# A two-layer decoder trunk: token-major retention norm, expert sums opened from the residual, and the last two expert groups added tile by tile

## The chip, the cores and the metric

One core of a Trainium2 chip runs the whole program. The metric is the device time of one execution in microseconds (us), the median of several. The engines are named as the profile names them: PE (TensorE), ACT (ScalarE), DVE (VectorE), POOL (GpSimd), SP (SyncE, which issues the DMAs).

## What is computed

256 tokens of 1024 channels go through two layers in float32. The parts that matter here:

```python
h = x @ w_in                                     # q, k, v, g, pool, lru and gate columns
o = (o_intra + o_cross)                          # retention, 4 heads of 128 channels
mu = o.mean(-1); var = square(o - mu).mean(-1)
o = (o - mu) * rsqrt(var + GN_EPS)               # norm over the 128 channels of a head
retention = silu(g) * o
conv = conv_b + sum_k shift(x_r, k) * conv_w[k]  # 4 taps, the RG-LRU branch
m = (gated sum of the three branches) @ w_out
x = layer_norm(ALPHA * x + m)
f = shared_expert(x) + sum over the 8 chosen of 64 experts
x = layer_norm(ALPHA * x + f)                    # the end of a layer
```

## The kernel before

The order of every engine's work is written out by hand, with semaphores between the engines. Channels lie on the partitions in the mixer; tokens lie on them (two tiles of 128, `x_tok[:, 0]` and `x_tok[:, 1]`) in the two layer norms and in the routing.

**Mixer.** The weights come in 72 pieces of 512 KB a layer, numbered 0 to 71, through a ring of four buffers. SP loads a piece (`piece`, L349), ACT rounds it to fp32r (`hi_part`, L855), and the rest is formed by POOL for even pieces and by DVE for odd ones (`lo_part`, L335). PE then runs 24 matmuls of 256 columns on each (L483 to L485). A chunk is two pieces. Pieces 0 to 11 are the pool and RG-LRU columns, 12 to 19 q and k, 20 to 23 v, 24 to 27 g, 28 to 63 the gates and branches, 64 to 71 `w_out`. On SP, one half of the first expert weights (`up_load(0, 0, 0)`, 2 MB into weight slot 0) stands behind piece 11 and ahead of piece 12. Between its pieces POOL forms the pooling sums (L1096 to L1114), in a fixed order: piece 10, L1099 to L1101, piece 12, L1103 to L1106, piece 14, piece 16. DVE does the convolution taps (L1276) and then the rotary step for q and k (L1298 to L1303, in a loop of two rounds). Both `hi_part` and the matmuls wait for the ring (`used`).

**Retention.** `mix_values` (L609, L610) writes channels by tokens. Mean and variance over channels are therefore matmuls with a table of 1/128: L632 for the mean, L649 for the variance, with the copies, squares and roots on ACT (L928, L935, L940, L962) and 128x512 subtractions, reciprocals and products on DVE (L1354, L1378 to L1384).

**Experts.** The 64 experts go in 16 groups of four (a "quad") per layer. A step is: the second matmul of the previous quad (`down_half`, L765), the first one of this quad (`up`, L755), the adds of the previous quad's results (`add`, L789: 16 matmuls of 512 columns into banks 0 to 3, bank `2t + half` for token tile t), the transposes (`turn`, L775 and L780) and the next gather (L737). ACT and DVE split each result into `y_hi` (L1013) and `y_lo` (L1549). The shared expert (`shared_down`, L721) starts the sums in banks 0 to 3.

**End of a layer.** The last step's adds, then the last `down_half`s with the last adds around them; DVE adds `ALPHA * x_tok` to each bank (L1598), takes statistics (L1602, L1235) and normalises both tiles (`norm`, L1240 to L1245). PE runs 31 dummy matmuls meanwhile (`warm`, L536, two instructions each) and goes back to the top of its layer loop, where `turn_x` (L546) transposes the new x. Every engine has such a layer loop. After the second layer SP stores the two tiles (L475).

## Time and profile before

| | us |
|---|---|
| runs | 1476.98, 1478.35, 1478.89 (median 1478.35) |
| the profiled execution | 1478.76 |
| its span, first to last instruction | 1476.9 |
| PE busy | 1455.2 |
| DVE busy | 612.6 |
| ACT busy | 426.0 |
| POOL busy | 277.1 |
| mean HBM traffic | 336 GB/s |

A matmul's duration in the trace runs on after the next has begun, so PE "busy" is not PE at its peak: the distance from one start to the next is its real cost. Idle time is shown in brackets with what ended it; a wait for several semaphores is put down to the one that came last.

### The profile page before, as it was taken

Reading aid. Unit: us, or ns where it says so; the run is one execution under the profiler, and the core shown is the slowest. Engines: PE = TensorE matmul, PEld = TensorE weight load, DVE = VectorE, ACT = ScalarE, POOL = GpSimd, SP = SyncE. Lnnn points to the kernel's source line nnn. Section 1 sums busy time; section 2 is a strip of 40 time slices with the busy share of each in tenths; the row PEclk is TensorE's granted clock in tenths of the full one; section 3 lists DMA queues with packets and bytes.
Section 4 is the critical chain, followed back from the end, with each engine's and each line's share of the span. In section 5 each row is a group of like instructions: output and inputs, shape, how many; then the busy total and the mean of one; then the engine's idle time right before and its main releaser. Section 6 shows DMA issues by size and latency. Waiting matters only on the chain.

```text
span 1476.9 us, 23074 instructions
## 1 busy us (share of the span) xinstructions
PE 1455.2 (99%) x8767; PEld 948.7 (64%) x8767; DVE 612.6 (41%) x933; ACT 426.0 (29%) x614; POOL 277.1 (19%) x214
## 2 busy tenths in 40 slices
PE   9999999999999999999999999999999999999998
PEld 8899997445544544454599999974454455445545
DVE  5877546222322232232458774462223222322324
ACT  4375552111211121112144754421112112111211
POOL 5753441000000000000066544310000000000000
PEclk9999999999999999999999999999999999999999
DMA  8666765899999999999575658558999999999993
GB/s 290 215 212 192 244 227 199 345 418 420 421 422 422 422 422 422 422 421 420 226 260 177 233 168 295 194 213 351 422 421 421 422 422 422 422 422 422 421 421 138
DMA packets 131640, 496.62 MB, mean 336 GB/s; under 512 B 6129, under 2 KB 74986, under 8 KB 81898
## 3 DMA queue, kind: packets, MB, share of 16 engines
q1 hardware_dynamic: 131544, 495.60, 85.4%
q8 instruction: 46, 0.75, 0.2%
q14 instruction: 32, 0.26, 0.1%
q10 hardware_dynamic: 18, 0.01, 0.0%
HBM read 494.53 MB, written 1.05 MB: 336 GB/s over the span
## 4 chain that ended last, share of the span: by engine, by line
PE 86%; issue 6%; DVE 3%; DMA 3%; POOL 1%; ACT 0%; SPq 0%; DVEq 0%; POOLq 0%; ACTq 0%
PE bank L755 29%; PE bank L765 14%; PE bank L789 8%; PE bank L737 7%; PE bank L483 7%; PE bank L485 7%; PE bank L484 7%; DMA raw<-in_w_in_dram 3%; PE bank L694 1%; PE bank L721 1%; PE bank L775 1%; PE bank L780 1%; POOL wlo L335 1%; PE bank L688 0%; PE bank L590 0%
## 5 line engine op out<-in xcount | busy, mean ns | idle before, releaser
L755 PE MATMUL bank<-weights,xg 128*64 128x512 f32 x2048 | 445.0, 593 | 0.0
L755 PEld LDWEIGHTS bank<-weights,xg 128*64 128x64 f32 x2048 | 147.0, 137 | 291.4 <-issue 291.2
L765 PE MATMUL bank<-weights,m_ht 128*64 128x512 f32 x1024 | 227.2, 596 | 0.7 <-ACT m_ht L1009 0.7
L483 PE MATMUL bank<-xs_hi,wlo 128*128 128x256 f32 x768 | 218.1, 284 | 6.7 <-POOL wlo L335 4.2
L484 PE MATMUL bank<-xs_lo,whi 128*128 128x256 f32 x768 | 214.4, 279 | 0.0
L485 PE MATMUL bank<-xs_hi,whi 128*128 128x256 f32 x768 | 214.2, 279 | 0.0
L335 POOL TENSOR_TENSOR wlo<-raw,whi 128x1024 fp32r<-128x1024 f32 x70 | 175.3, 2505 | 182.0 <-ACT whi L855 179.0
L855 ACT ACTIVATE whi<-raw 128x1024 fp32r<-128x1024 f32 x144 | 150.2, 1059 | 155.8 <-PE bank L485 81.8
L1146 POOL TENSOR_TENSOR pick_w<-pick,weight 128x224 f32<-128x224 f32 x64 | 34.6, 561 | 851.1 <-PE bank L780 834.4
L1554 DVE TENSOR_TENSOR m_t<-bank,m_sg 128x256 f32<-128x256 f32 x64 | 27.2, 425 | 356.3 <-ACT m_sg L1005 356.3
L1549 DVE SCALAR_TENSOR_TENSOR y_lo<-bank,slot_gate,y_hi 128x512 fp32r<-128x512 f32 x128 | 96.1, 751 | 166.8 <-ACT y_hi L1013 166.8
L335 DVE TENSOR_TENSOR wlo<-raw,whi 128x1024 fp32r<-128x1024 f32 x72 | 115.4, 1602 | 103.8 <-ACT whi L855 103.8
L765 PEld LDWEIGHTS bank<-weights,m_ht 128*64 128x64 f32 x1024 | 71.2, 137 | 131.4 <-issue 127.5
L483 PEld LDWEIGHTS bank<-xs_hi,wlo 128*128 128x128 f32 x768 | 145.8, 190 | 9.1 <-POOL wlo L335 4.6
L484 PEld LDWEIGHTS bank<-xs_lo,whi 128*128 128x128 f32 x768 | 146.2, 190 | 1.4 <-issue 1.4
L485 PEld LDWEIGHTS bank<-xs_hi,whi 128*128 128x128 f32 x768 | 145.9, 190 | 0.0
L1005 ACT ACTIVATE m_sg<-bank 128x256 f32<-128x256 f32 x64 | 24.5, 383 | 405.8 <-PE bank L755 405.8
L1013 ACT ACTIVATE y_hi<-bank,slot_gate 128x512 fp32r<-128x512 f32 x128 | 87.9, 687 | 145.7 <-PE bank L765 145.7
L737 PE MATMUL bank<-pick,xs_lo 128*128 128x224 f32 x512 | 118.6, 281 | 0.0
L737 PE MATMUL bank<-pick,xs_hi 128*128 128x224 f32 x512 | 115.9, 273 | 0.0
L789 PE MATMUL bank<-y_lo,pick_t 128*128 128x512 f32 x256 | 104.3, 407 | 0.0
L1540 DVE COPY xg<-bank 128x448 f32<-128x448 f32 x64 | 40.0, 625 | 150.0 <-PE bank L737 150.0
(247 smaller groups left out, 1759.0 us busy)
## 6 DMA issues: line engine op xcount, KB each, us to landing
weights<-in_exp_w_dram SPq DMA_DIRECT2D x192, 2048.0 KB, 18.5
raw<-in_w_in_dram SPq DMA_DIRECT2D x104, 512.0 KB, 4.8
raw<-in_w_branch_dram SPq DMA_DIRECT2D x24, 512.0 KB, 4.7
raw<-in_w_out_dram SPq DMA_DIRECT2D x16, 512.0 KB, 3.8
shw<-in_sh_w_dram SPq DMA_DIRECT2D x6, 1024.0 KB, 5.0
lnp<-in_ln_g_dram SPq DMA_DIRECT2D x4, 512.0 KB, 7.1
lnp<-in_ln_b_dram SPq DMA_DIRECT2D x4, 512.0 KB, 8.7
tab<-in_tables_dram SPq DMA_DIRECT2D x2, 766.0 KB, 8.1
```

The costliest lines, as they stand in the source:

```text
L335: vec.tensor_tensor(wlo[:, s], raw[:, s], whi[:, s].bitcast(F32), ALU.subtract).then_inc(which.sem, 1)
L483: nc.tensor.matmul(o, a_lo, b_hi, start=start, stop=False, skip_group_check=True)
L484: nc.tensor.matmul(o, a_hi, b_lo, start=False, stop=False, skip_group_check=True)
L485: return nc.tensor.matmul(o, a_hi, b_hi, start=False, stop=stop, skip_group_check=True)
L737: mm = nc.tensor.matmul(o, lhs, pick[:, t].rearrange("p e c -> p (e c)"), start=t == 0 and part == 0, stop=t == 1 and part == 1)
L755: mm = nc.tensor.matmul(bank[UP_BANK[X]][64 * e:64 * e + 64, :], xg[:, k, 2 * X + e], slots[n % SLOTS][:, :, e, k * FE:(k + 1) * FE], star ...
L765: mm = nc.tensor.matmul(bank[Y_BANK[i]][64 * e:64 * e + 64, :], m_ht[:, X, j, 64 * e:64 * e + 64], slots[n % SLOTS][:, X, e, j * D + half ...
L789: mm = nc.tensor.matmul(bank[2 * t + half][:, :], pick_t[:, X, t * P:(t + 1) * P], y[:, i], start=False, stop=False, skip_group_check=True)
L855: return nc.scalar.activation(o, i, ACT.Copy)
L1013: nc.scalar.activation(y_hi[:, i], bank[Y_BANK[i]][:, :], ACT.Copy, scale=slot_gate[:, i // 2:i // 2 + 1]).then_inc(y_hi_done, 1)
L1540: v_.tensor_copy(xg_rows(g), gathered_rows(g)).then_inc(xg_dve, 1)
L1549: v_.scalar_tensor_tensor(y_lo[:, i], bank[Y_BANK[i]][:, :], slot_gate[:, i // 2:i // 2 + 1], y_hi[:, i].bitcast(F32), ALU.mult, ALU.subtr ...
```

## The change

- `mix_values` swaps its operands and writes tokens by channels, so the norm over a head is `bn_stats` and `bn_aggr` on DVE along the free axis, one small root on ACT, and a `tensor_scalar` for each of the eight pieces of 128x128. Eight transposes on PE bring the result back, ahead of gate chunk 3. The mean and variance matmuls and their ACT and DVE steps go.
- ACT writes `ALPHA * x_tok` into banks 0 to 3 ahead of the shared expert (`open_sums`), and the sums start there; DVE's four additions at the layer's end go.
- The adds of the last two quads come by token tile: tile 0 first, tile 1 held back. The last quad's results therefore get buffers of their own (`y2_hi`, `y2_lo`, `pick_t2`) in weight slot 0. The final norm (`sum_norm`) goes tile by tile, straight from the banks.
- `up_load(0, 0, 0)` moves behind the v pieces on SP, since slot 0 is in use at the layer's end.
- ACT's layer loop and DVE's rotary loop are unrolled; the convolution's tap 3 moves behind the second rotary step; the dummy Sigmoid (L875) that loads a table at the top of a layer goes; piece 0 of the next layer is rounded ahead of tile 1's root; the dummy matmuls fall from 31 to 23.

```diff
-WARM_FIRST, WARM_BETWEEN, WARM_TURNED, WARM_SUM = 15, 2, 6, 31
+WARM_FIRST, WARM_BETWEEN, WARM_TURNED, WARM_SUM = 15, 2, 6, 23
...
-                up_load(0, 0, 0)
                 with sp.Fori(0, 2) as i:
                     for u in range(4):
                         piece(l, in_piece(l, Q0C + (u // 2) * CW + 2 * CW * i, u % 2), P_QK + u, 4, i)
                 for u in range(4):
                     piece(l, in_piece(l, V0C + (u // 2) * CW, u % 2), P_V + u)
+                up_load(0, 0, 0)
...
                 def mix_values(h):
-                    v, to = val[:, :, h * P:(h + 1) * P], bank[6 + h // 2][:, (h % 2) * S:(h % 2 + 1) * S]
-                    nc.tensor.matmul(to, v[:, 0], decayed[:, h % 2, 0:S], start=h % 2 == 0, stop=False, skip_group_check=True)
-                    return nc.tensor.matmul(to[:, P:S], v[:, 1], decayed[:, h % 2, S:S + P], start=False, stop=True, skip_group_check=True)
+                    v, d = val[:, :, h * P:(h + 1) * P], decayed[:, h % 2]
+                    to = [bank[6 + t][:, h * P:(h + 1) * P] for t in range(T)]
+                    nc.tensor.matmul(to[0], d[:, 0:P], v[:, 0], start=True, stop=True, skip_group_check=True)
+                    nc.tensor.matmul(to[1], d[:, P:S], v[:, 0], start=True, stop=False, skip_group_check=True)
+                    return nc.tensor.matmul(to[1], d[:, S:S + P], v[:, 1], start=False, stop=True, skip_group_check=True)
...
-                for pair in range(2):
-
-                    pe.wait_ge(o_sb.sem, o_sb(l, pair + 1))
-                    nc.tensor.matmul(bank[4 + pair][:, :], tb("mean"), ret[:, pair], start=True, stop=True).then_inc(mean_ps.sem, 1)
...
-                    if v < 2:
-
-                        pe.wait_ge(o_sq.sem, o_sq(l, v + 1))
-                        nc.tensor.matmul(bank[6 + v][:, :], tb("mean"), (tmp1, tmp2)[v][:], start=True, stop=True).then_inc(var_ps.sem, 1)
+                    if v == 2:
+
+                        pe.wait_ge(o_unit.sem, o_unit(l, 8))
+                        for h in range(H):
+                            for t in range(T):
+                                mm = nc.tensor.transpose(bank[4 + h // 2][:, (h % 2) * S + t * P:(h % 2) * S + (t + 1) * P], ret[:, t, h * P:(h + 1) * P], ident)
+                        mm.then_inc(o_turned.sem, 1)
...
                     for i in range(4):
-                        add(i)
+                        add(i, (0,) if last else range(T))
...
-                add(0)
+                second = dict(parts=(y2_lo, y2_hi), places=pick_t2)
+                add(0, (0,), **second)
                 down_half(11, 3)
+                pe.wait_ge(y_lo_done, 16 * b_last + 14)
+                add(1, (0,), **second)
+                pe.wait_ge(y_lo_done, 16 * b_last + 15)
+                add(2, (0,), **second)
+                add(0, (1,))
+                pe.wait_ge(y_lo_done, 16 * b_last + 16)
+                add(3, (0,), **second).then_inc(added[0], 1)
                 for i in range(1, 4):
-                    pe.wait_ge(y_lo_done, 16 * b_last + 13 + i)
-                    mm = add(i)
-                    if i > 1:
-                        mm.then_inc(added[i - 2], 1)
+                    add(i, (1,))
+                for i in range(4):
+                    mm = add(i, (1,), **second)
+                mm.then_inc(added[1], 1)
                 warm(WARM_SUM, ident, 4)
...
-            with act.Fori(0, DEPTH) as l:
+            for l in range(DEPTH):
...
+                def open_sums(t):
+                    for half in range(2):
+                        nc.scalar.activation(bank[2 * t + half][:, :], x_tok[:, t, half * 512:(half + 1) * 512], ACT.Copy, scale=ALPHA).then_inc(opened.sem, 1)
+
+                open_sums(0)
...
+                for t in range(T):
+                    act.wait_ge(ln.sem, ln(l, (15, 21)[t]))
+                    nc.scalar.activation(sd[:, t:t + 1], mv[:, t, 1:2], ACT.Sqrt, bias=eps[:, 0:1]).then_inc(ln_sd.sem, 1)
+                    if t == 0 and l + 1 < DEPTH:
+                        hi_part(l + 1, 0)
...
+            def sum_norm(l):
+
+                def spread(t, first):
+                    dve.wait_ge(added[t], l + 1)
+                    for half in range(2):
+                        v_.bn_stats(stats[:, t, half], bank[2 * t + half][:, :]).then_inc(ln.sem, 1)
+                    wait_alone(dve, ln, l, first + 2)
                     v_.bn_aggr(mv[:, t], stats[:, t, 0:2].rearrange("p a b -> p (a b)")).then_inc(ln.sem, 1)
+                    dve.wait_ge(ln.sem, ln(l, first + 3))
...
+                spread(0, 12)
+                centre(0)
+                scale(0, 16)
+                spread(1, 18)
+                centre(1)
+                scale(1, 22)
...
-                    for k in ((1,), (2, 3))[u]:
+                    for k in (1, 2)[u:u + 1]:
                         conv_tap(k)
...
+                        if u + 2 * i == 1:
+                            conv_tap(3)
```

`centre(t)` subtracts the mean and multiplies by the gain, half by half from the two banks; `scale(t)` takes the reciprocal of the root and does the last 128x1024 step. The first transposes of the next layer wait for tile 0 alone, as before.

## Rows read from the trace of the kernel before

**Rows 1.** The page, part 1: busy us, share of the span, instructions.

```profile
PE 1455.2 (99%) x8767; PEld 948.7 (64%) x8767; DVE 612.6 (41%) x933; ACT 426.0 (29%) x614; POOL 277.1 (19%) x214
```

**Rows 2.** PE's waits: waiting line, releaser, us in total, times, longest.

```profile
PE bank L483 <- POOL wlo L335: 4.2, 2, 2.2
```

**Rows 3.** Timeline of PE: start, us, instruction, idle before; layer 0, then layer 1.

```profile
61.48 0.28 PE L483 MATMUL bank<-xs_hi,wlo 128*128 128x256 f32 x1
...
778.53 0.28 PE L485 MATMUL bank<-xs_hi,whi 128*128 128x256 f32 x1
780.83 0.39 PE L483 MATMUL bank<-xs_hi,wlo 128*128 128x256 f32 x1 [2.02 <-POOL wlo L335]
...
791.88 0.39 PE L483 MATMUL bank<-xs_hi,wlo 128*128 128x256 f32 x1 [0.77 <-DVE wlo L335]
...
794.72 0.28 PE L483 MATMUL bank<-xs_hi,wlo 128*128 128x256 f32 x1
```

**Rows 4.** Windows: length, busy of PE, PEld, DVE, ACT, POOL; clock, DMA, GB/s.

```profile
782.00:784.00 2.00, 2.00 (x12) 2.00 (x11) 2.00 (x4) 0.61 (x1) 1.65 (x3) 0.50 0.90 262
```

**Rows 5.** Timeline of ACT in layer 1: piece 12.

```profile
777.29 1.06 ACT L855 ACTIVATE whi<-raw 128x1024 fp32r<-128x1024 f32 x1 [5.55 <-DMA raw<-in_w_in_dram]
```

**Rows 6.** Timeline of POOL: layer 0, then pieces 12 and 14 of layer 1.

```profile
43.55 0.19 POOL L1101 COPY pool_b<-pooled 128x6 f32<-128x6 f32 x1 [0.17 <-POOL pool_b L1100]
...
776.21 0.19 POOL L1101 COPY pool_b<-pooled 128x6 f32<-128x6 f32 x1 [0.17 <-POOL pool_b L1100]
778.43 2.35 POOL L335 TENSOR_TENSOR wlo<-raw,whi 128x1024 fp32r<-128x1024 f32 x1 [2.02 <-ACT whi L855]
...
784.92 4.95 POOL L335 TENSOR_TENSOR wlo<-raw,whi 128x1024 fp32r<-128x1024 f32 x2 [0.56 <-POOL pool_b L1106]
```

**Rows 7.** DVE's groups by shape, taps 3 and 2: busy us, mean ns, idle.

```profile
L1276 DVE SCALAR_TENSOR_TENSOR conv<-mix,parl,conv 128x253 f32<-128x253 f32 x8 | 11.9, 1545 | 0.0
...
L1276 DVE SCALAR_TENSOR_TENSOR conv<-mix,parl,conv 128x254 f32<-128x254 f32 x8 | 4.6, 631 | 0.0
```

**Rows 8.** Chain of work that ended last: start, us, what; transposes, mean, variance.

```profile
689.12 0.44 PE bank L775 x4
...
838.63 1.81 PE bank L632 x4
848.76 0.86 PE bank L649 x2
```

**Rows 9.** Timeline of DVE in the retention's stretch of layer 0.

```profile
113.76 1.23 DVE L335 TENSOR_TENSOR wlo<-raw,whi 128x1024 fp32r<-128x1024 f32 x1 [2.15 <-ACT whi L855]
...
135.21 3.35 DVE L1378 RECIPROCAL tmp<-tmp 128x512 f32<-128x512 f32 x1
```

**Rows 10.** Chain of work at the end of layer 1: the last step's adds.

```profile
1447.56 3.90 PE bank L789 x16
```

**Rows 11.** Timeline at the end of layer 1, DVE.

```profile
1461.81 0.75 DVE L1549 SCALAR_TENSOR_TENSOR y_lo<-bank,slot_gate,y_hi 128x512 fp32r<-128x512 f32 x1 [2.25 <-ACT y_hi L1013]
...
1463.12 1.29 DVE L1598 SCALAR_TENSOR_TENSOR x_tok<-x_tok,bank 128x512 f32<-128x512 f32 x2 [0.56 <-PE bank L789]
...
1466.94 1.29 DVE L1602 BATCH_NORM_STATS2 stats<-x_tok 128x6 f32<-128x512 f32 x2
...
1468.68 1.28 DVE L1240 SCALAR_TENSOR_TENSOR x_tok<-x_tok,mv,lnp 128x1024 f32<-128x1024 f32 x1
...
1470.08 1.28 DVE L1245 SCALAR_TENSOR_TENSOR x_tok<-x_tok,sd,lnp 128x1024 f32<-128x1024 f32 x1
...
1472.59 1.28 DVE L1245 SCALAR_TENSOR_TENSOR x_tok<-x_tok,sd,lnp 128x1024 f32<-128x1024 f32 x1
```

**Rows 12.** Timeline from layer 0 to layer 1, PE and DVE.

```profile
730.59 7.08 PE L536 MATMUL bank<-tab 128*128 128x128 f32 x62
...
739.75 1.41 PE L546 MATMUL bank<-tab,x_tok 128*128 128x128 f32 x8 [2.08 <-DVE x_tok L1240]
...
742.70 0.69 DVE L328 TENSOR_TENSOR wlo<-raw,whi 128x512 fp32r<-128x512 f32 x1 [2.05 <-issue]
```

More of the change, by code:

```diff
@@ L536, in warm, with turn_x @@
                     nc.tensor.matmul(bank[to][:, 0:P], tile, tile, start=True, stop=True)
-            def turn_x(l, done, normed, between):
+            def turn_x(l, done, normed, between, to):
                 for t in range(T):
@@ L782, in turn, with add @@
                     mm.then_inc(pick_t_ps, 1)
-                def add(i):
+                def add(i, tiles=range(T), parts=(y_lo, y_hi), places=pick_t):
                     X, half = i // 2, i % 2
-                    for t in range(T):
-                        for y in (y_lo, y_hi):
-                            mm = nc.tensor.matmul(bank[2 * t + half][:, :], pick_t[:, X, t * P:(t + 1) * P], y[:, i],
+                    for t in tiles:
+                        for y in parts:
+                            mm = nc.tensor.matmul(bank[2 * t + half][:, :], places[:, X, t * P:(t + 1) * P], y[:, i],
                                                   start=False, stop=False, skip_group_check=True)
@@ L933, in _ @@
                 nc.scalar.activation(sg[:], bank[1][:, :], ACT.Sigmoid).then_inc(g_sg.sem, 1)
[L934 to L935 removed]
                 act.wait_ge(lru.sem, lru(l, 3))
                 nc.scalar.activation(rg[:], rg[:], ACT.Sqrt).then_inc(lru_root.sem, 1)
[L938 to L940 removed]
+                act.wait_ge(o_stats.sem, o_stats(l, 16))
+                nc.scalar.activation(o_rs, o_mv[:, :, 1], ACT.Sqrt, bias=eps[:, 1:2]).then_inc(o_sd.sem, 1)
                 def gates(j, v, b, i, first):
@@ L958, in _ @@
                         copy_hi(br_hi[:, 1], rg[:]).then_inc(br_hi_done.sem, 1)
-                    if v == 2:
-                        for pair in range(2):
-                            act.wait_ge(var_ps.sem, var_ps(l, pair + 1))
-                            nc.scalar.activation((tmp1, tmp2)[pair][:], bank[6 + pair][:, :], ACT.Sqrt, bias=eps[:, 1:2]).then_inc(o_sd.sem, 1)
-                act.wait_ge(o_norm.sem, o_norm(l, 6))
+                act.wait_ge(o_norm.sem, o_norm(l, 2))
                 act.wait_ge(used.sem, used(l, P_GL + 12))
@@ L1290, in _ @@
                 wait_alone(dve, rope_act, l, 2)
-                with dve.Fori(0, 2) as i:
+                for i in range(2):
                     for u in range(2):
@@ L1351, in _ @@
                 v_.tensor_tensor(gate_g[:, 1], bank[1][:, :], sg[:], ALU.mult).then_inc(evac.sem, 1)
-                for pair in range(2):
-                    dve.wait_ge(mean_ps.sem, mean_ps(l, pair + 1))
-                    v_.tensor_tensor(ret[:, pair], ret[:, pair], bank[4 + pair][:, :], ALU.subtract).then_inc(o_dev.sem, 1)
+                dve.wait_ge(o_ps.sem, o_ps(l, 2))
+                for t in range(T):
+                    for h in range(H):
+                        v_.bn_stats(o_st[:, t * H + h], bank[6 + t][:, h * P:(h + 1) * P]).then_inc(o_stats.sem, 1)
+                wait_alone(dve, o_stats, l, 8)
+                for i in range(T * H):
+                    v_.bn_aggr(o_mv[:, i], o_st[:, i]).then_inc(o_stats.sem, 1)
                 dve.wait_ge(gelu_tanh.sem, gelu_tanh(l, 1))
@@ L1391, in _ @@
                 lru_scan(0)
+                dve.wait_ge(o_sd.sem, o_sd(l, 1))
+                v_.reciprocal(o_rs, o_rs).then_inc(o_rstd.sem, 1)
                 merge(0, 0, True)
                 lo(l, P_GL + 7)
+                dve.wait_ge(o_rstd.sem, o_rstd(l, 1))
+                for t in range(T):
+                    unit_norm(t)
                 lru_scan(1)
@@ L1405, in _ @@
                 merge(2, 0, True)
-                unit_norm(0, 0)
                 lo(l, P_GL + 13)
-                unit_norm(1, 0)
-                for k in (1, 2):
-                    unit_norm(0, k)
-                    unit_norm(1, k)
+                dve.wait_ge(o_turned.sem, o_turned(l, 1))
+                for pair in range(2):
+                    v_.tensor_tensor(ret[:, pair], bank[4 + pair][:, :], gate_g[:, pair], ALU.mult).then_inc(o_norm.sem, 1)
                 merge(3, 0, True)
@@ L1591, in _ @@
                 for i in range(4):
-                    y_rest(4 * b_last + 3, i)
-                for half in range(2):
-                    dve.wait_ge(added[half], l + 1)
-                    for t in range(T):
-                        z = x_tok[:, t, half * 512:(half + 1) * 512]
-                        ins = v_.scalar_tensor_tensor(z, z, ALPHA, bank[2 * t + half][:, :], ALU.mult, ALU.add)
-                    ins.then_inc(route.sem, 1)
-                    dve.wait_ge(route.sem, route(l, 46 + half))
-                    for t in range(T):
-                        v_.bn_stats(stats[:, t, half], x_tok[:, t, half * 512:(half + 1) * 512]).then_inc(ln.sem, 1)
-                norm(l)
+                    y_rest(4 * b_last + 3, i, y2_hi, y2_lo)
+                sum_norm(l)
 def kernel(**inputs):
```

98 lines of the change are left out of this document (43 added, 55 removed).

## The prediction

> **What bounds the kernel now.** The page first: PE is busy 99% of the span and no other engine passes half of it [rows 1]. As starts overlap in that figure, the list of PE's waits is read next: its largest entry is a wait for POOL's rest of a weight piece, 4.2 us in two times, one per layer [rows 2]. So nearly all of the span is PE work in order, and a change gains in three ways only: less PE work, PE's few holes closed, and less time at the ends of layers, where PE runs dummy matmuls while DVE normalises.
>
> The timeline shows the holes. In layer 1 the last matmul of piece 11 starts at 778.53 and the first of piece 12 at 780.83, after 2.02 of idle; piece 15 starts late too, at 791.88, for DVE's rest, and piece 16 at 794.72 [rows 3]. A piece is 24 matmuls, 2.84 when it follows a hole (791.88 to 794.72), about 2.73 otherwise (its first matmul costs 0.1 more after a hole). Without holes piece 16 would start at 778.65 + 4 x 2.73 = 789.6; 5.1 is lost. The gaps are 3.2 of it. The rest is the clock: in 782 to 784 the granted clock is 0.50, the 1.2 GHz level, and twelve matmuls are seen in 2 us [rows 4].
>
> **The front of the mixer.** ACT idles 5.55 ahead of piece 12, for its DMA [rows 5]; the 2 MB of `up_load(0, 0, 0)` lie just ahead of that piece in SP's queue. Moved behind the v pieces it delays only the g pieces, by those same 5 us at most, and PE is then a dozen pieces from needing them; I take 0, and if that cover were gone 5 us per layer would be the bound. What is late next is POOL. It has finished L1101 at 776.40 and then waits 2.02 for piece 12 [rows 6], so it could start at about 776.6. From its piece 12 to its piece 14 there are 6.49 (778.43 to 784.92), all its own work, and a piece takes 4.95 / 2 = 2.45 [rows 6]. So piece 12 is ready at 779.0, piece 14 at 776.6 + 6.49 + 2.45 = 785.55. PE needs them at 778.65 and near 784.6: two holes of 0.4 and 1.0 take the place of the long one. Piece 16 then starts at 785.6 + 2.84 + 2.73 = 791.2, **3.5 earlier**. In layer 0 POOL is free at 43.74 [rows 6]: piece 14 at 43.95 + 6.49 + 2.45 = 52.9, piece 16 at 58.5 against 61.48 [rows 3], **3.0**. Holes of 1 us didn't lower the clock: after the one ahead of 791.88 a piece took 2.84 [rows 3]. Bounds: 2.2 in all (only the gap at piece 15 goes, and its counterpart) to 10.2 (all of it, 5.1 per layer).
>
> The gap at piece 15 goes because tap 3 leaves DVE's path: its four steps per layer take 1545 ns each against 631 for tap 2's [rows 7], though they do the same work. Behind the second rotary step they stand ahead of DVE's piece 19, with 1.5 to 6.2 us. Everything of DVE up to there is now earlier, but the second rotary step still waits for pieces 14 and 15 (791.2), so the taps run from about 794 to 797 with the mean of the two prices, piece 19 is ready by 798.4, and PE needs it at 791.2 + 3 x 2.73 = 799.4. Cost 0; at the high price it is 2.3 per layer. The trace shows that these steps are stretched while POOL works [rows 6, 7]. The Trainium skill ("SBUF — State Buffer", Who interferes with whom) says that a DVE instruction with two SBUF inputs and a POOL instruction that reads SBUF exclude each other for a whole instruction. By that rule the taps can also push POOL's pieces back; it is the second rival.
>
> **Retention.** Per layer the mean goes (1.81) and two variance matmuls (0.86 each) [rows 8]: 3.53. The eight transposes are 0.11 each, as four are 0.44 [rows 8]: 0.88. `mix_values` has 384 float32 columns per head before and after (256 + 128, or three times 128): 0, within 0.2. Net 2.65 per layer, **5.3**. Bounds 4.5 to 7.1 (transposes dearer by 0.4 or free). Around it, DVE gains eight statistics of 128 columns (a quarter to all of a 512-column one, 0.65 in the pair [rows 11]: 1.3 to 5.2), as many tiny aggregates and eight scalings, and loses two 3.35 reciprocals [rows 9], two subtractions and two products. It is the lighter for it, and has 2.15 of idle ahead of its piece there [rows 9]. PE's new wait stands ahead of gate chunk 3, some 20 us of PE work behind the last `mix_values`; queued behind it are only PE's own gate pieces. ACT loses two 128x512 copies, squares and roots and a table load. Cost 0; if DVE were 20 us late, the wait would show in full.
>
> **Expert sums.** ACT's four writes go where it is idle, ahead of the shared expert, whose PE step comes only behind the first quad's `up`: 0. The 32 steps of four experts themselves are untouched. DVE's four additions go from the layer's end.
>
> **End of layer 1.** The last step has eight adds rather than sixteen; sixteen are 3.90 [rows 10], and as the first of a series is the slowest I take 1.8. One more pair of adds (2 x 0.24) leaves the place ahead of the last `down_half`. Its result's rest, done at 1462.56 [rows 11], is so done 2.3 earlier, 1460.3. Two adds later, and 0.25 for the last to drain, tile 0 is whole at 1461.05. A tile then costs DVE: statistics 1.29; 0.40 for the aggregate, from the end of the last statistics (1468.23) to the next start (1468.68) being 0.45 for two; centring with the reciprocal 1.40 (1468.68 to 1470.08); scaling 1.28 [rows 11]. That is 4.37: tile 0 ends at 1465.4, tile 1 at 1469.8. Its fourteen adds (3.4) are done near 1464.3, under tile 0's norm; if not, their excess counts. Before, the last step ended at 1472.59 + 1.28 = 1473.87 [rows 11]. **4.1** earlier; the closing store is the same. Bounds 2.5 (statistics from a bank dearer by 0.3 each, ACT's root late by a rounding) to 5.
>
> **From layer 0 to layer 1.** DVE's 4.1 isn't what counts here, PE is. It does as many adds and meets one short wait, 0.2 later in all. Of 62 dummy instructions in 7.08 [rows 12] 16 go: 1.8. Then comes 2.08 of idle ahead of the first transposes, put down to x_tok; but DVE has 2.05 of the same kind at the same turn with nothing to wait for ("issue") [rows 12], so I read it as the turn of the loop. It stays. **1.6**. The x tiles are ready by then (736.5 at the latest, in layer 0's time, against 738.1). Bounds 0 to 3.7 (the idle goes too).
>
> **The sum.** 3.5 + 3.0 + 5.3 + 4.1 + 1.6 = 17.5. 1478.76 - 17.5 = 1461.3; the median of the runs lies 0.4 below the profiled one, so **1461**.
>
> **The rivals.**
> 1. POOL is no limit, or the turn of the loop is cheap. If POOL's steps shrink without its wait, pieces 12 and 14 come in time: 3.7 more, 1457. If PE's 2.08 is truly a wait for x, it goes with tile 0's early norm: 2 more, 1459. For the first: POOL's steps were stretched beside DVE. Against the second: the transposes start 1.6 after tile 0 was scaled. The Trainium skill ("Advanced Engine Details and Errata", Control Flow Timing) gives branches some 51 to 108 ns. By that the second would hold; the row of DVE speaks against it. 0.14.
> 2. The taps and POOL's pieces hold each other up, so that a hole of over 2 us stays in each front and the 1.2 GHz stretch behind it too. The gaps at piece 12 shrink by little: the front gives 2.2 instead of 6.5, 1465.5. For it: 1545 against 631 ns [rows 7]. Against it: POOL would start piece 12 nearly 2 us before PE's old hole ended. 0.17.
> 3. The tile order does nothing, as DVE's reads of tile 0's banks wait for PE's adds to tile 1 to end: tile 0 then starts at 1464.3, the end is 1473.0, the gain there 0.9 and the time 1464.5. Against it: DVE read bank 0 at 1463.12 while PE still added [rows 11]. 0.04.
> 4. Slower: the shorter run of dummy matmuls leaves PE at the 1.2 GHz level behind the layer's turn, and it doesn't come back. Each us of full-speed work costs one more; it is slower than before by over 3 us from 20.5 us of such work on, and through the front up to the q and k pieces (60 us) it is 30: 1491. Against it: the same level in the front lasted no longer than the stretch between two pieces [rows 3, 4]. 0.04.
>
> The forecast has 0.60, with a range of its own of 1459 to 1464; 0.01 is left for no change (the parts not on the path after all). The range over the cases is 1456.5 to 1466.5. About 0.2%, 3 us, is what a measurement can tell from no change. Faster 0.95, same 0.01, slower 0.04.
>
> **What would show it.** PE's idle ahead of piece 12 at most 1 us, with one of about 1 ahead of piece 14, both on POOL, none ahead of 15; no 0.50 clock there; piece 16 some 12.6 us behind the end of piece 11 in layer 1. The retention's PE stretch shorter by 2.65 and no wait at the transposes. DVE's last two tiles 8.7 us in all, with the second tile's statistics right behind the first's scaling. About 2 us of idle at PE's turn of the loop. The prediction is wrong if a hole over 2 us stays in the front, if ACT's straight code shows idle named issue on the path, or if the g pieces come late behind the 2 MB.

## The result, and the profile after

| | before | after |
|---|---|---|
| median of the runs, us | 1478.35 (1476.98 to 1479.31) | 1485.82 (1480.63 to 1486.69) |
| the profiled execution | 1478.76 | 1484.30 |
| its span | 1476.9 | 1482.5 |

The change made the kernel slower: the ratio is 1.004, with a 95% interval of 1.0025 to 1.0055. The forecast was 1461. The five runs of each scatter over 2.3 and 6.1 us, but 17 later runs of the kernel before spread over 5.3 (1477.36 to 1482.63), so these two numbers don't show that the scatter grew.

The start of each piece's first matmul in PE's timeline gives the length of every stretch. A few of them, with "12 to 20" from the first matmul of piece 12 to that of piece 20:

| stretch, us (layer 0, layer 1) | before | after | difference of both |
|---|---|---|---|
| piece 0 to 12 | 35.25, 35.89 | 34.44, 34.30 | -2.4 |
| 12 to 20 (q and k, r/i) | 28.03, 28.07 | 34.00, 36.11 | +14.0 |
| 20 to 40 (v, g, retention) | 66.36, 66.36 | 65.55, 65.54 | -1.6 |
| 40 to 64 (gates) | 66.56, 66.56 | 68.37, 68.37 | +3.6 |
| 64 to the last quad | 491.86, 491.83 | 491.33, 491.43 | -0.9 |
| from there to the layer's end | 44.54, 43.29 | 41.40, 39.45 | -7.0 |

With 0.1 at the start the differences make the 5.6 between the spans. The end of the layers gave what was wanted. Two rows are losses, and neither stood in the sum: 12 to 20, and the gates, whose code is the same in both kernels.

**The front.** PE's waits of the kernel after: waiting line, releaser, us in total, times, longest.

```profile
PE bank L487 <- DVE wlo L339: 10.2, 4, 5.6
...
PE bank L487 <- POOL wlo L339: 2.0, 4, 0.7
```

The two waits on POOL of 2.2 us [rows 2] are gone, as forecast, and only short ones are left there. A larger entry has come in their place, on DVE. In PE's timeline of layer 1 the three instructions with idle ahead of them in this stretch are the first matmuls of pieces 14, 15 and 19:

```profile
787.84 0.39 PE L487 MATMUL bank<-xs_hi,wlo 128*128 128x256 f32 x1 [0.41 <-POOL wlo L339]
...
791.61 0.39 PE L487 MATMUL bank<-xs_hi,wlo 128*128 128x256 f32 x1 [0.67 <-DVE wlo L339]
...
808.78 0.58 PE L487 MATMUL bank<-xs_hi,wlo 128*128 128x256 f32 x1 [5.55 <-DVE wlo L339]
```

Piece 19 comes 5.55 us late, and what follows it runs at half clock. Windows of the kernel after, columns as in [rows 4]:

```profile
806.00:808.00 2.00, 0.00 (x0) 0.00 (x0) 2.00 (x1) 0.00 (x0) 1.65 (x1) 1.00 0.00 0
808.00:810.00 2.00, 1.22 (x5) 1.22 (x6) 1.97 (x3) 0.00 (x0) 0.00 (x0) 0.50 0.00 2
810.00:812.00 2.00, 2.00 (x12) 2.00 (x11) 1.93 (x4) 0.00 (x0) 0.00 (x0) 0.50 1.02 304
812.00:814.00 2.00, 2.00 (x11) 2.00 (x11) 0.63 (x1) 0.00 (x0) 0.00 (x0) 0.50 1.01 424
```

Twelve matmuls in 2 us, where full speed gives 17. In layer 0 the hole is shorter, 3.29. Holes and half clock make nearly all of the 6 and 8 us of the table's second row; some 0.5 of each is the slower pace of the pieces that the gates show below (e2 measures it). Why DVE is late stands in its timeline of layer 1, together with POOL's. First DVE: taps 1 and 2, a small step on the parameters, the last product and the addition of the rotary step, tap 3, and the low part of piece 19.

```profile
776.98 5.62 DVE L1304 SCALAR_TENSOR_TENSOR conv<-mix,parl,conv 128x255 f32<-128x255 f32 x4
...
784.28 3.79 DVE L1304 SCALAR_TENSOR_TENSOR conv<-mix,parl,conv 128x254 f32<-128x254 f32 x4
787.99 2.37 DVE L1316 TENSOR_SCALAR parl<-lam_t 128x4 f32 x1
...
792.91 0.69 DVE L1328 TENSOR_TENSOR tmp<-bank,rope_cs 64x512 f32<-64x512 f32 x1
793.63 2.06 DVE L1331 TENSOR_TENSOR qk<-tmp,tmp 128x512 f32<-128x512 f32 x1
...
798.90 2.91 DVE L1331 TENSOR_TENSOR qk<-tmp,tmp 128x512 f32<-128x512 f32 x1
801.74 3.67 DVE L1304 SCALAR_TENSOR_TENSOR conv<-mix,parl,conv 128x253 f32<-128x253 f32 x4
805.33 3.40 DVE L339 TENSOR_TENSOR wlo<-raw,whi 128x1024 fp32r<-128x1024 f32 x1
```

Then POOL over the same time:

```profile
778.75 2.40 POOL L339 TENSOR_TENSOR wlo<-raw,whi 128x1024 fp32r<-128x1024 f32 x1 [0.24 <-POOL pool_b L1114]
...
785.36 4.97 POOL L339 TENSOR_TENSOR wlo<-raw,whi 128x1024 fp32r<-128x1024 f32 x2 [0.56 <-POOL pool_b L1119]
792.75 2.40 POOL L339 TENSOR_TENSOR wlo<-raw,whi 128x1024 fp32r<-128x1024 f32 x1 [2.41 <-ACT whi L869]
798.87 2.40 POOL L339 TENSOR_TENSOR wlo<-raw,whi 128x1024 fp32r<-128x1024 f32 x1 [3.72 <-ACT whi L869]
...
805.31 2.34 POOL L1127 TENSOR_TENSOR pooled<-pooled,mix 128x1024 f32<-128x1024 f32 x1 [0.18 <-POOL pooled L1126]
```

The pairs fit. The rotary addition is issued at 798.90, 0.03 behind POOL's step, and ends at 801.81: POOL's end (801.27) and 0.54 more. The low part of piece 19 is issued at 805.33, 0.02 behind POOL's L1127, and ends at 808.73: POOL's end (807.65) and 1.08 more. So a DVE step with two SBUF inputs that comes upon a POOL step waits until that has ended. The same addition with POOL idle takes 0.69 and the same low part 1.22. The Trainium skill ("SBUF — State Buffer", Who interferes with whom) says that such a pair shares its ports by an exclusive lock held for a whole instruction, and that issue order decides who waits; these rows agree. The product at 792.91 has one of its inputs in a bank and kept its 0.69 beside POOL's step. The tiny L1316 has no second SBUF tile among its inputs and was held up all the same, 2.37 to POOL's end where the next one like it took 0.16. From 776 to 812 DVE has no idle time at all, so each such wait is passed on to the next low part.

**The gates.** The windows of 885 to 935, in layer 1's gates, with no hole and no change of clock, of the kernel before:

```profile
885.00:935.00 50.00, 50.00 (x435) 50.00 (x434) 23.24 (x24) 24.40 (x32) 22.58 (x10) 1.00 0.85 287
```

and of the kernel after:

```profile
885.00:935.00 50.00, 50.00 (x423) 50.00 (x422) 18.75 (x21) 23.03 (x31) 21.35 (x9) 1.00 0.78 263
```

The granted clock is 1.00 in both, and 12 matmuls fewer are started. Two of every three gate pieces read `xs` as the moving operand, beside the stationary one that is loaded as weights. In these there are 0.118 us from one start to the next in place of 0.113, 2.84 for a piece in place of 2.73. The third, a branch piece, reads `br_hi` and `br_lo` and takes 2.86 in both kernels. The diff has one line that reaches this code without naming it: `scratch`, four bytes per partition that took 32, is gone, and the weight slots behind it with `whi`, `wlo` and `raw` moved from a multiple of 64 bytes to an odd multiple of 32.

**The end of layer 1**, DVE, beside [rows 11]:

```profile
1468.88 0.75 DVE L1580 SCALAR_TENSOR_TENSOR y_lo<-bank,slot_gate,y_hi 128x512 fp32r<-128x512 f32 x1 [1.79 <-ACT y_hi L1022]
1470.53 1.29 DVE L1249 BATCH_NORM_STATS2 stats<-bank 128x6 f32<-128x512 f32 x2 [0.90 <-PE bank L795]
...
1473.74 1.28 DVE L1264 SCALAR_TENSOR_TENSOR x_tok<-x_tok,sd,lnp 128x1024 f32<-128x1024 f32 x1
1474.94 1.29 DVE L1249 BATCH_NORM_STATS2 stats<-bank 128x6 f32<-128x512 f32 x2
...
1478.14 1.28 DVE L1264 SCALAR_TENSOR_TENSOR x_tok<-x_tok,sd,lnp 128x1024 f32<-128x1024 f32 x1
```

Two tiles in 8.89 us (1470.53 to 1479.42), the second right behind the first. **The turn of the layer**, PE and DVE, beside [rows 12]:

```profile
736.32 5.30 PE L540 MATMUL bank<-tab 128*128 128x128 f32 x46
743.17 1.12 PE L550 MATMUL bank<-tab,x_tok 128*128 128x128 f32 x8 [1.56 <-DVE x_tok L1264]
...
744.92 0.69 DVE L332 TENSOR_TENSOR wlo<-raw,whi 128x512 fp32r<-128x512 f32 x1 [1.77 <-issue]
```

### The profile page after: what moved, and what is told of

Same layout as the page of the kernel before. It is cut to its first block, busy times and chain, and to the rows that moved or that the text cites. A ratio compares the mean times of both kernels' runs of the same rounds, so it can differ in the third digit from the quotient of the medians.

```text
span 1482.5 us, 22963 instructions
## 1 busy us (share of the span) xinstructions
PE 1457.4 (98%) x8751; PEld 953.9 (64%) x8751; DVE 607.3 (41%) x969; ACT 416.6 (28%) x606; POOL 274.3 (19%) x214
## 4 chain that ended last, share of the span: by engine, by line
PE 82%; issue 11%; POOL 5%; DVE 2%; POOLq 0%; ACT 0%; DVEq 0%
PE bank L761 29%; PE bank L771 14%; PE bank L795 8%; PE bank L743 7%; PE bank L487 6%; PE bank L488 6%; PE bank L489 6%; POOL wlo L339 2%; PE bank L699 1%; PE bank L727 1%; PE bank L781 1%; PE bank L786 1%; POOL lam_t L1083 1%; PE bank L693 0%; POOL pooled L1126 0%
## 5 line engine op out<-in xcount | busy, mean ns | idle before, releaser
L487 PE MATMUL bank<-xs_hi,wlo 128*128 128x256 f32 x768 | 220.0, 286 | 13.5 <-DVE wlo L339 10.2
L488 PE MATMUL bank<-xs_lo,whi 128*128 128x256 f32 x768 | 217.9, 284 | 0.0
L489 PE MATMUL bank<-xs_hi,whi 128*128 128x256 f32 x768 | 217.8, 284 | 0.0
L339 DVE TENSOR_TENSOR wlo<-raw,whi 128x1024 fp32r<-128x1024 f32 x72 | 108.8, 1511 | 111.3 <-ACT whi L869 110.8
```

The source lines that it names most:

```text
L339: vec.tensor_tensor(wlo[:, s], raw[:, s], whi[:, s].bitcast(F32), ALU.subtract).then_inc(which.sem, 1)
L487: nc.tensor.matmul(o, a_lo, b_hi, start=start, stop=False, skip_group_check=True)
L488: nc.tensor.matmul(o, a_hi, b_lo, start=False, stop=False, skip_group_check=True)
L489: return nc.tensor.matmul(o, a_hi, b_hi, start=False, stop=stop, skip_group_check=True)
```

## The experiments

Two causes stood to be told apart: the address of the slots, and the queue of DVE in the front (with the rivals: the place of tap 3, the move of the 2 MB, POOL's steps). Medians are given against the kernel before, run beside each batch (1479.95, 1479.28 and 1479.83).

**e1, the 32 bytes back in the changed kernel.**

```diff
         eps = keep("eps", [2])
+        keep("pad", [1])
```

> The changed kernel with 32 bytes of padding where the 32-byte tile `scratch` lay, so that the weight slots and all tiles behind them have the addresses of the kernel before. Theory A (the address): dropping `scratch` moved the ring's whi and wlo from a multiple of 64 bytes to an odd multiple of 32, and each of the 120 pieces whose weights are the stationary operand takes 2.84 us instead of 2.73. Then a piece is back at 2.73 here and the time falls by up to 13 us, less what the hole ahead of piece 19 takes back as PE comes there sooner: 1472 to 1478. Theory B (something else in the change slows PE, such as the unrolled code or the chip of that day): pieces stay at 2.84 and the time at 1484 to 1487.

1478.05 (1473.98 to 1482.96), ratio 0.9987 (0.9974 to 0.9999), so 7.8 us faster than the changed kernel. A gate piece that reads `xs` takes 2.73 again:

```profile
885.00:935.00 50.00, 50.00 (x435) 50.00 (x434) 19.42 (x22) 23.54 (x31) 21.85 (x9) 1.00 0.79 272
```

The holes ahead of piece 19 stay (5.71 and 6.14 from start to start), so the address doesn't make them. The time is at the edge of what was expected, since fewer than the 120 pieces of the expectation change their pace.

**e2, the kernel before with its slots shifted by the same 32 bytes.** `scratch` becomes a third column of `eps`.

```diff
-        eps = keep("eps", [2])
-        scratch = keep("scratch", [1])
+        eps = keep("eps", [3])
+        scratch = eps[:, 2:3]
```

> The kernel before with nothing changed but that `scratch` becomes a third column of `eps`, which takes no room of its own: everything behind it moves down by 32 bytes. Theory A (the address): a piece takes 2.84 us instead of 2.73, and the kernel is 8 to 13 us slower, 1487 to 1491. Theory B: no change, 1478 within 1.5.

1485.16 (1483.95 to 1487.32), ratio 1.0032 (1.0020 to 1.0043): 5.2 slower with the same instructions. That is less than the 8 to 13 expected. By stretches the profiled executions show 0.5 to 0.6 per layer more from 12 to 20, 1.1 from 20 to 40 and 1.8 from 40 to 64, 6.8 in all, of which the experts and the pieces up to 12 give back 1.0. Its window shows the slow spacing:

```profile
885.00:935.00 50.00, 50.00 (x424) 50.00 (x423) 24.44 (x23) 24.29 (x33) 22.36 (x9) 1.00 0.78 265
```

**e8, the kernel before with 32 bytes behind the slots**, so that `whi`, `wlo` and `raw` stay and all else moves.

```diff
+        keep("pad", [8])
         r1 = slot_at[1]
```

> The kernel before with 32 bytes put behind the weight slots: whi, wlo and raw stay where they were, on a multiple of 64 bytes, and all tiles behind them move by 32 bytes. It tells whose address sets the time of a piece. Theory (the stationary operand read by the weight load): pieces at 2.73 to 2.74 us as in the kernel before, 66.6 us from piece 40 to piece 64, time within 1 us of it; the expert stage, whose tiles move, may be 0.3 us per layer shorter, as in both shifted runs. Rival (tiles behind the slots, such as the split inputs of the branches, or any shift of the whole): 2.84 us a piece, 68.4 us from piece 40 to 64, and some 5 us more in all, as in the shifted run.

1479.47, ratio 0.9998 (0.9989 to 1.0007), and no slow spacing:

```profile
885.00:935.00 50.00, 50.00 (x438) 50.00 (x437) 21.89 (x23) 24.48 (x32) 23.11 (x10) 1.00 0.85 288
```

So the slow spacing needs the slots shifted; `xs` lies ahead of them and never moved, and the tiles behind them alone don't bring it. But it isn't the address of the stationary weights alone either. The kinds of piece differ in what else they read (us for 24 matmuls, for `w_out` 12 of 512 columns, by the starts):

| pieces (stationary operand; moving operand) | before | slots and all behind shifted (e2) | only the tiles behind shifted (e8) |
|---|---|---|---|
| gate (`whi`, `wlo`; `xs`) | 2.73 | 2.84 | 2.73 |
| branch (`whi`, `wlo`; `br`) | 2.86 | 2.87 | 2.80 |
| v (`xs`; `whi`, `wlo`) | 3.02 | 2.99 | 3.02 |
| `w_out` (`br`; `whi`, `wlo`) | 2.72 | 2.72 | 2.80 |

A stationary tile shifted alone slowed the pieces, a moving tile shifted alone quickened them a little, and both shifted together changed 0.01 at most. In e8 the branch and `w_out` pieces nearly cancel (0.5 less and 0.6 more per layer). Why is open. In the front, kernels with aligned slots run at 2.72 or at 2.83 over long rows of pieces (pieces 5 to 10 of the kernel before: 2.72 in layer 0, 2.83 in layer 1), and those with shifted slots at 2.84 throughout. The hope of a faster expert stage by the tiles behind the slots failed: it stayed at 439.52 us per layer; it was 0.3 shorter only where the slots were shifted.

**e3, tap 3 back ahead of DVE's piece 15**, all else as changed (slots shifted).

```diff
-                    for k in (1, 2)[u:u + 1]:
+                    for k in ((1,), (2, 3))[u]:
...
-                        if u + 2 * i == 1:
-                            conv_tap(3)
```

> The changed kernel with the convolution's tap 3 back at its old place, ahead of DVE's piece 15. Theory C (the place): the holes of 3.6 and 5.8 us ahead of piece 19 and the 1.2 GHz stretches behind them come from tap 3 standing just ahead of DVE's piece 19. They go, a hole of about 1 us ahead of piece 15 stays, and the time falls by 8 to 14 us. Theory D (DVE's whole chain): DVE and POOL shut each other out, DVE has no idle time from piece 11 to piece 20, and wherever tap 3 stands the sum of the holes from piece 12 to piece 20 stays within 2 us of the changed kernel's; the holes only move to piece 15 to 17. The time stays within 4 us.

1478.83, ratio 0.9988 (0.9976 to 1.0001). No hole ahead of piece 19, but one ahead of piece 15 (2.16 idle in layer 1); 12 to 20 takes 30.87 and 30.98, still 2.3 more than in the kernel before with the same shift (e2, 28.61 and 28.59). It is 7 us faster than the changed kernel, so neither theory held in full: the gain is under the 8 to 14 of the one and over the 4 of the other, and the holes of layer 1 came down from 6.6 to 2.8 us in sum, which is more than a move of the same debt.

**e4, tap 3 behind DVE's piece 19**, ahead of the third rotary step (slots shifted).

```diff
                 for i in range(2):
                     for u in range(2):
                         lo(l, P_QK + 2 * u + 3, 4, i)
+                        if u + 2 * i == 2:
+                            conv_tap(3)
...
-                        if u + 2 * i == 1:
-                            conv_tap(3)
```

> The changed kernel with tap 3 behind DVE's piece 19 instead of ahead of it, still ahead of the third rotary step. Theory C: the hole ahead of piece 19 shrinks by tap 3's 3.7 us, to under 2.3, which leaves the clock at its full level; 3 to 6 us come back per layer, less a hole of up to 1 us ahead of the gate matmuls that need the convolution: 8 us faster than the changed kernel. Theory D: the hole reappears at the next thing that DVE delivers (piece 21 or the banks of the third rotary step), and the time stays within 4 us.

1475.44, ratio 0.9977 (0.9963 to 0.9992). The long hole is gone, but DVE's lateness shows at the next place where PE needs it, the r/i matmuls that read `conv`. PE's waits:

```profile
PE bank L594 <- DVE conv L1304: 2.6, 2, 2.1
```

That is 10 us faster than the changed kernel, near theory C's 8, with the hole moved on as in theory D. So with the load moved the place of tap 3 decides where the debt of DVE is paid, and makes it dearer or cheaper by 7 to 10 us; it doesn't make the debt.

**e7, POOL's pooling sums cut short** in the aligned kernel of e1. All pooling steps behind the first two write one or two columns, as in the two shown; the pooled values are left out.

```diff
-                    step(g.tensor_tensor(pooled[:, h], src[:, h], inv_n[:, h], ALU.mult))
-                step(g.tensor_tensor(pooled[:], pooled[:], xp, ALU.subtract))
+                    step(g.tensor_tensor(pooled[:, h, 0:2], src[:, h, 0:2], inv_n[:, h, 0:2], ALU.mult))
+                step(g.tensor_tensor(pooled[:, :, 0:2], pooled[:, :, 0:2], xp[:, :, 0:2], ALU.subtract))
```

> The changed kernel with the 32 bytes back (aligned), tap 3 where the change has it, and POOL's sums of the pooling branch behind the first one cut to two columns each: the pooled values are left out. Theory (VectorE's steps with two SBUF inputs are held up while POOL works on SBUF, and so VectorE comes late to its low part of piece 19): taps 1 and 2 take 2.3 to 2.6 us for their shapes and not 5.6 and 3.8, tap 3 takes about 1.7 and not 3.7, the low part of piece 19 is ready before TensorE wants it, and the holes of 5.7 and 6.1 us ahead of piece 19 shrink to under 1 us; the holes ahead of pieces 14 and 15 go too. Rival (VectorE's own queue of work is too long whatever POOL does): the hole ahead of piece 19 stays above 2.5 us in both layers.

1464.58 in its one execution, 13.5 us less than the median of e1 and 9.4 less than the fastest of e1's ten, with all of PE's and DVE's work in place. 12 to 20 falls from 35.41 and 34.94 to 25.15 and 27.63. Tap 3 takes what it should, and the low part of piece 19 too. DVE in layer 1:

```profile
789.63 1.65 DVE L1305 SCALAR_TENSOR_TENSOR conv<-mix,parl,conv 128x253 f32<-128x253 f32 x4
791.20 1.21 DVE L340 TENSOR_TENSOR wlo<-raw,whi 128x1024 fp32r<-128x1024 f32 x1
```

The expectation missed on taps 1 and 2 (3.72 and 5.94): POOL's low parts are still there, start as the taps do (766.87 and 772.48 beside 767.01 and 772.39) and hold them up. One hole of 1.23 stays ahead of piece 19 in layer 1, none in layer 0. With the long hole it was POOL's work that made DVE late, and not the length of DVE's own queue.

**e5, e1 and e4 together.**

> The changed kernel with both findings of the first four runs taken together: the 32 bytes are back, so that the weight slots stand on a multiple of 64 bytes, and tap 3 of the convolution runs behind VectorE's part of piece 19, ahead of the third rotary step. Theory (the two causes are separate and their costs add): a piece takes 2.73 to 2.74 us, no hole ahead of piece 19, some 0.7 to 2.4 us of idle ahead of the first r/i matmul; from piece 20 on the segments of the aligned run, up to piece 20 those of the run with tap 3 behind piece 19. Sum against the aligned run (span 1481.2, 1478.05): its two holes of 5.7 and 6.1 us and the half clock behind them go, 14 us in all, and 1 to 2 us come back ahead of r/i: 1466 to 1469. Rival (one cause only: the slower pieces hid in the same waits): the alignment brings nothing on top of the 1475.4 of the tap behind 19 alone, 1474 to 1476.

1472.13 (1470.44 to 1475.03), ratio 0.9944 (0.9932 to 0.9957). Each cure still gains beside the other (e4 alone has 0.9977), but the two together bring 13.7 us by the medians where one by one they brought 7.8 and 10.4, and the expected 1466 to 1469 was too low. There are two waits of 2.2 ahead of r/i, where I had taken 1 to 2 in all, and the half clock behind each; e4 had one of 2.1 and one of 0.5. Timeline of PE, then windows, in layer 1:

```profile
806.52 5.41 PE L595 MATMUL bank<-conv,small_w 128*128 128x256 f32 x16 [2.22 <-DVE conv L1305]
```

```profile
807.00:809.00 2.00, 2.00 (x9) 1.69 (x8) 1.90 (x4) 0.00 (x0) 0.00 (x0) 0.74 0.99 418
809.00:811.00 2.00, 2.00 (x6) 1.56 (x6) 1.97 (x3) 1.97 (x3) 0.00 (x0) 0.50 0.94 326
```

**e6, e5 with the 2 MB load back behind piece 11.**

```diff
+                up_load(0, 0, 0)
                 with sp.Fori(0, 2) as i:
...
-                up_load(0, 0, 0)
                 for u in range(4):
                     piece(l, in_piece(l, G0C + (u // 2) * CW, u % 2), P_G + u)
```

> The kernel of the run beside it (aligned, tap 3 behind piece 19) with the 2 MB load of the first expert weights back behind piece 11, as in the kernel before. What this move is worth. As predicted: piece 12 waits for its weights again, piece 13 runs at half clock, so pieces 12 to 16 take 13.9 us and not 13.2, and the stage up to piece 20 as before; about 1 to 2 us per layer, 2 to 4 us in all, slower than the run beside it. Rival: the wait for the DMA of piece 12 only gives POOL the time that it needs anyway, so the two run alike, within 1 us, as the holes ahead of pieces 14 and 15 vanish in exchange.

1465.09 (1464.47 to 1469.77), ratio 0.9911 (0.9896 to 0.9926), **the fastest of the kernels that leave nothing out, and faster than both given ones**. Both expectations were wrong, the first in sign: taking the wait for the DMA away costs 7 us in this kernel. There are waits on POOL of 5.8 us in six times, and none of DVE's low parts nor of `conv`.

**e9, e6 with tap 3 where the change has it**, the aligned changed kernel with nothing but the load back.

> The changed kernel with the 32 bytes back (aligned) and the 2 MB load back behind piece 11; tap 3 stays where the change has it, behind the second rotary step. It completes the square of load (moved, back) and tap 3 (there, behind piece 19); the other corners had spans of 1481.2 (moved, there), 1473.2 (moved, behind) and 1462.7 (back, behind). Theory (moving the load is what makes VectorE late: with the wait for the weights of piece 12 POOL starts its 2.4 us low part only after VectorE's tap 1 is through, and the taps no longer wait behind it; VectorE then has some 2 us to spare ahead of piece 19): the hole ahead of piece 19 stays under 1.5 us per layer and the time is 1464 to 1468. Rival (the place of tap 3 ahead of piece 19 costs its 6 us whatever the load does): 1472 to 1476 with holes of 4 to 6 us ahead of piece 19.

The five times are 1465.19, 1465.81, 1467.09, 1473.83 and 1482.08, ratio 0.9905 (0.9890 to 0.9920): three within the expectation and two some 8 and 16 us above. The middle one is 11.0 below e1, which has the same tap 3 and the load moved. The trace is that of the 1473.83, and its two layers differ, 35.64 us from 12 to 20 in layer 0, 27.57 in layer 1. It is one program, so this run shows the mechanism best. PE's long wait for piece 19 stands in layer 0 only:

```profile
74.45 0.58 PE L488 MATMUL bank<-xs_hi,wlo 128*128 128x256 f32 x1 [6.03 <-DVE wlo L340]
```

The layers part at tap 1. DVE in layer 0, then in layer 1:

```profile
42.15 5.05 DVE L1305 SCALAR_TENSOR_TENSOR conv<-mix,parl,conv 128x255 f32<-128x255 f32 x4
...
776.41 2.85 DVE L1305 SCALAR_TENSOR_TENSOR conv<-mix,parl,conv 128x255 f32<-128x255 f32 x4
```

and POOL's piece 12:

```profile
44.53 2.39 POOL L340 TENSOR_TENSOR wlo<-raw,whi 128x1024 fp32r<-128x1024 f32 x1 [0.24 <-POOL pool_b L1115]
...
779.76 2.38 POOL L340 TENSOR_TENSOR wlo<-raw,whi 128x1024 fp32r<-128x1024 f32 x1 [1.21 <-ACT whi L870]
```

In layer 1 POOL still waited for its weights, 1.21, and started 0.50 after the last tap had ended (779.26). In layer 0 it waited 0.24 and got in as the last of the four was issued: that step alone took 2.67 in place of 0.47. The 2.2 us are kept to the end of the stretch and bring further encounters. So the wait for the DMA, a hole by the list of waits, was also what let DVE through.

**e10, e1 with the load and tap 3 back in their old places**: of the change only the norm, the opened sums, the order by tile and ACT's straight loop are left.

> The changed kernel with the 32 bytes back, the load back behind piece 11 and tap 3 back ahead of piece 15: of the change only the retention norm, the opened sums with the order by token tile, and the unrolled ACT loop with the first high part carried over are left. The prediction's terms for these are 5.3, 4.1 and 1.6 us, 11.0 in all: 1468.3 beside the 1479.3 of the kernel before. Theory that these three hold and that all loss came from the front of the mixer and the address: 1466 to 1470, with pieces 12 to 20 at 28 us per layer as before. Rival (part of the gain seen in these stretches is the clock or the alignment, not the change): 1471 to 1474.

1468.00 (1467.17 to 1471.09), ratio 0.9925 (0.9911 to 0.9938). 12 to 20 takes 28.53 and 28.01, as before. The sum for these parts had been 11.0, and it measures 11.8, though not part by part as forecast (below). The loss came from the front and the address.

**e11, the kernel before with nothing but the load moved.**

> The kernel before with nothing but the 2 MB load moved from behind piece 11 to ahead of piece 24, as the change does. The prediction counted on this for a gain: the wait for the weights of piece 12 (2.35 us per layer and the half clock behind it) goes. Theory now (the wait let POOL fall behind VectorE's taps; without it the two hold each other up, and tap 3 and tap 2 hold piece 15 longer): no gain, pieces 12 to 20 take 29.5 to 31 us and not 28.05, the stretch up to piece 12 is 0.5 to 1.5 us shorter, in all 1 to 4 us slower, 1480 to 1483. Rival (the prediction's step): 3 to 5 us faster, 1474 to 1476, as a hole of 2.35 us per layer goes and only 1.4 us of POOL's holes come.

1480.31, ratio 1.0002 (0.9993 to 1.0011): nothing gained, though the load is out of the way, and nothing lost that the interval shows, where 1 to 4 us were expected. 12 to 20 takes 28.77 and 30.22 in place of 28.03 and 28.07, the stretch up to 12 is 0.5 and 1.3 shorter. In layer 1 the hole ahead of piece 12 fell from 2.02 to 0.28, and the one ahead of piece 15 grew from 0.77 [rows 3] to 2.28:

```profile
790.78 0.58 PE L483 MATMUL bank<-xs_hi,wlo 128*128 128x256 f32 x1 [2.28 <-DVE wlo L335]
```

## Why the prediction was wrong, step by step

**The front, forecast 6.5 faster, measured 11.6 slower** (both layers, from piece 0 to 20; about 1 us of it is the address). Two steps failed. The first is the move of the load: the 3.5 and 3.0 us counted for the hole at piece 12 took POOL's start there as the end of the story. POOL's limit at pieces 12 and 14 came as worked out (holes of 0 and 0.41 in layer 1, 0 and 0.68 in layer 0, forecast 0.4 and 1.0), but its earlier start put it onto DVE's taps. The second is the cost of tap 3: "piece 19 is ready by 798.4, and PE needs it at 791.2 + 3 x 2.73 = 799.4. Cost 0; at the high price it is 2.3 per layer." Piece 19 was ready at 808.7, in a layer that began 2.35 later than before (747.30 against 744.95). The price of the tap itself was right: it took 3.67, within the 1.5 to 6.2. Wrong was its start, 801.7 for the forecast 794, because "Everything of DVE up to there is now earlier" didn't hold. Only tap 3 was priced with stretching, and tap 1 went from 2.63 to 5.62 us, and the two rotary additions from 1.37 and 0.69 to 2.06 and 2.91. The low part of piece 19 was counted with 1.4 and took 3.40, as it already had in the kernel before. DVE had no idle left to take any of it up. Tap 1 and that low part in the kernel before:

```profile
774.88 2.63 DVE L1276 SCALAR_TENSOR_TENSOR conv<-mix,parl,conv 128x255 f32<-128x255 f32 x4
...
799.32 3.42 DVE L335 TENSOR_TENSOR wlo<-raw,whi 128x1024 fp32r<-128x1024 f32 x1
```

The aligned kernels with all else as changed show which of the two matters more (medians, us):

| | tap 3 ahead of piece 15 | ahead of piece 19 | behind piece 19 |
|---|---|---|---|
| load behind piece 11 | 1468.00 (e10) | 1467.09 (e9) | 1465.09 (e6) |
| load behind the v pieces | not run (with slots shifted 1478.83, e3) | 1478.05 (e1) | 1472.13 (e5) |

With the load in its old place tap 3 costs nothing ahead of piece 19, as forecast, in three executions of five. The load's move costs 11 us there and 7 with tap 3 behind piece 19, and in the kernel before (e11) it was worth nothing. "The gap at piece 15 goes" failed too: 0.67 stayed of 0.77.

**The clock** was part of the front's price. After holes of 0.4 to 0.9 the pieces ran on at full speed, as forecast, and after the 1.68 ahead of piece 14 in e6 too; after 2.2 (e5) and 5.6 the granted clock was 0.50.

**What isn't in the diff's prose: the address.** The prediction priced unchanged pieces at 2.73. Those that read `xs` took 2.84. Measured both ways it is 7.8 us (e1 against the changed kernel) and 5.2 (e2 against the kernel before). No term, bound or rival had it, so the range couldn't hold the time even with the front's part right.

**Retention, 5.3 forecast; about 3.4 measured.** In e10, with aligned slots, pieces 20 to 41 take 67.31 and 67.53 against 69.11. The mean was worth 1.69 (1.81 forecast), the variances 1.71, the transposes cost 0.87 (0.88 forecast). What was missed is a new hole behind the first scores, where PE meets POOL's piece 24; e10:

```profile
90.40 0.39 PE L488 MATMUL bank<-xs_hi,wlo 128*128 128x256 f32 x1 [0.33 <-POOL wlo L340]
```

With the first matmul's slower start it costs 0.6 per layer. The load doesn't make it, since it stands in its old place here; what does was not tried. No wait showed at the transposes.

**End of layer 1, 4.1 forecast, 3.84 measured.** Two tiles took 8.89 (8.7 forecast). Rival 3 is out: DVE read tile 0's banks at 1470.53 while PE went on adding to tile 1 until 1473.6.

**From layer 0 to layer 1, 1.6 forecast, 3.1 measured** (2.9 in e10, 1.6 in e1). The dummies gave the 1.8, and the idle at the turn stayed, at 1.56 of 2.08. DVE's 1.77 named issue at the same turn speaks again for the turn of the loop, and so does ACT: it had 2.48 of issue there in the kernel before, and none now that its loop is unrolled. The Trainium skill ("Advanced Engine Details and Errata", Control Flow Timing) gives branches 51 to 108 ns; these rows don't fit it, if the turn is what they show. The rest lies in the level of the clock at which the transposes run, and that differs from run to run. The granted clock was 0.50 from 741 to 743 in the kernel before, with the eight transposes of tile 1 in 1.91, and 1.00 in the kernel after, with 1.04; in e1 it was 0.50 from 745 to 748.

**The rivals.** Rival 2, taps and POOL holding each other up, named the mechanism, and at 0.17 and 1465.5 it was rated and priced too low: it took the front's gain to 2.2 at the worst, where it can fall below nothing. Rival 4, a clock that stays down after the turn, didn't happen. ACT's straight code shows no idle named issue, and the g pieces didn't come late through the load: their small hole at piece 24 is 0.33 in e10 as well, where the load stands in its old place.

**The scatter.** Two places decide themselves anew in each execution. One is the encounter of tap 1 and POOL's piece 12, of which e9 shows both outcomes, some 8 us apart (35.64 and 27.57). The other is the stretch from piece 64 to the first quad, which is 52.1 in some layers and 53.8 in others of the same kernel (e1 52.1 in layer 0 and 53.8 in layer 1, e5 the other way round). The cause of the second was not tried.

## What to carry to other kernels

Before moving a transfer out of the way, ask which engine its wait delays and whom that engine would otherwise disturb: where POOL and DVE both work on SBUF, list DVE's steps with two SBUF inputs between two deadlines and give each the length of the POOL step that it may meet, not only the step that is moved. A queue without idle hands each such loss to its next deadline; a step moved behind that deadline is paid at the one after. And compare the addresses of all tiles before and after, PE's stationary and moving tiles relative to each other: a small buffer taken out between them shifts them, and the pace of unchanged code is the first thing to look at in the new trace.

## What the hardware showed beyond the forecast

- The gate pieces' matmuls (stationary weights 128x128 in fp32r, 256 columns of `xs`) start 0.113 us apart with the weights on a multiple of 64 bytes and 0.118 with them 32 bytes off and `xs` in its place, at a granted clock of 1.00 in both (e1, e2, e8). Where both operands had moved by 32 bytes, the pace stayed (2.87 for 2.86 a branch piece, 2.72 a `w_out` piece, e2). The expert stage, which reads its weights from the same slots, was 0.3 us per layer faster with the shift. Why was not tried.
- A DVE step held up by POOL ends as POOL's step does plus about its own time (798.90 and 805.33 above); half a microsecond in the order of two instructions decided over 8 us of the layer (e9).
- A wait for a DMA can pay: with ACT's wait of 5.5 us ahead of piece 12 the kernel ran at 1465.1, without it at 1472.1 (e6, e5).
